# VectorE's order in an attention loop: a unit's reciprocal ahead of the next maximum, and convolution taps split three and nine

## What was changed

VectorE's instructions for the reciprocal of unit u-2 now stand ahead of the maximum of unit u, no longer behind the taps that follow it. Behind the maximum of an even unit come three taps, behind that of an odd one nine; before, six came behind each. The number of taps is the same.

```diff
+            TAPS_BESIDE = (3, 9)
             conv = {"n": 0}
...
             taps(60)
             for u in range(len(UNITS) + 2):
+                if u >= 2:
+                    w = u - 2
+                    dve.wait_ge(at["exp"], w + 1)
+                    if w >= 2:
+                        dve.wait_ge(at["norm"], w - 1)
+                    v.reciprocal(mx[:, 6 + w % 2:7 + w % 2], mx[:, 4 + w % 2:5 + w % 2]).then_inc(at["rd"], 1)
                 if u < len(UNITS):
                     x = u % 2
                     dve.wait_ge(at["s"], u + 1)
                     if u >= 2:
                         dve.wait_ge(at["nmx"], u - 1)
                     v.reduce_max(mx[:, x:x + 1], A[x][:, 0:T], AX).then_inc(at["mx"], 1)
-                    taps(6)
-                if u >= 2:
-                    w = u - 2
-                    dve.wait_ge(at["exp"], w + 1)
-                    if w >= 2:
-                        dve.wait_ge(at["norm"], w - 1)
-                    v.reciprocal(mx[:, 6 + w % 2:7 + w % 2], mx[:, 4 + w % 2:5 + w % 2]).then_inc(at["rd"], 1)
+                    taps(TAPS_BESIDE[x])
                 if u == 13:
```

## The computation

```python
def attend(q, k, v):
    s = jnp.einsum('bqhd,bkhd->bhqk', q, k).astype(jnp.float32) * MLA_SCALE
    p = jax.nn.softmax(s, axis=-1).astype(v.dtype)
    return jnp.einsum('bhqk,bkhd->bqhd', p, v)

def conformer_conv(u, conv_w, conv_b, ln_g, ln_b):
    a, gt = jnp.split(u, 2, axis=-1)
    y = a * jax.nn.sigmoid(gt)
    y = lax.conv_general_dilated(y, conv_w[:, None, :], ...) + conv_b      # 31 taps, 512 channels
    return jax.nn.silu(layer_norm(y, ln_g, ln_b))
...
    oc = attend(mla_queries(cqc, q_g, w_uq), kc, vc)
    yc = jnp.concatenate([oc.reshape(B, hc.shape[1], -1), conformer_conv(cuc, ...)], axis=-1) @ w_out
```

## The kernel as it stood

| what | before |
|---|---|
| time, median of 3 (us) | 2536.29 (2534.46 to 2539.07) |
| the profiled execution: its time, its span (us) | 2532.21, 2530.2 |
| TensorE matmul busy | 1956.2 us (77%) |
| VectorE busy | 1671.2 us (66%) |
| ScalarE busy | 1159.4 us (46%) |
| mean granted TensorE clock | 0.862 of full speed |
| attention loop, from the first scores to the last maximum (us of the span) | 105.6 to 172.7 |

### Profiler output for the unedited kernel

One profiled execution on the slowest core, in us unless ns is written; L12 is line 12 of the kernel. 1 busy time (PEld: TensorE's weight loads), 2 busy tenths in 40 slices (PEclk: granted clock), 3 DMA queues, 4 the chain that ended last, 5 costly groups with the idle time before them and its releaser, 6 DMA issues. The chain is left out here.

```text
span 2530.2 us, 31698 instructions
## 1 busy us (share of the span) xinstructions
PE 1956.2 (77%) x10844; PEld 935.4 (37%) x10844; DVE 1671.2 (66%) x4157; ACT 1159.4 (46%) x3156; POOL 891.4 (35%) x808
## 2 busy tenths in 40 slices
PE   8999877888786767777877776799997776666765
PEld 5667432443341212333333331478752221122110
DVE  1634589887667667767576867473557666666665
ACT  2342456776635444544453544412335444444444
POOL 0001334544334444444344444100114444444442
PEclk9989898888898878888989998899998877788675
DMA  9554999999999999999999999895169999999997
GB/s 369 206 192 131 411 424 418 422 403 409 425 425 427 426 425 426 426 425 426 422 416 426 426 426 427 295 373 175 73 247 412 426 426 427 426 426 427 427 427 308
DMA packets 146418, 952.22 MB, mean 376 GB/s; under 512 B 16464, under 2 KB 22096, under 8 KB 44752
## 3 DMA queue, kind: packets, MB, share of 16 engines
q0 software_dynamic: 113472, 847.30, 80.2%
q1 hardware_dynamic: 32784, 102.89, 11.1%
HBM read 949.07 MB, written 1.05 MB: 376 GB/s over the span
## 5 line engine op out<-in xcount | busy, mean ns | idle before, releaser
L1080 PE MATMUL pY<-uv,diag 64*64 64x512 f32 x6144 | 992.5, 740 | 504.7 <-ACT diag L1156 485.7
L961 POOL DMA_INDIRECT uv<-uv_dram,idx x768 | 866.5, 1128 | 1270.8 <-PE pY L1080 1027.3
L1314 DVE SCALAR_TENSOR_TENSOR uv<-uv,H 128x1024 f32<-128x1024 f32 x768 | 939.7, 1224 | 535.3 <-DMA uv<-uv_dram,idx 520.6
L1080 PEld LDWEIGHTS pY<-uv,diag 64*64 64x64 f32 x6144 | 194.2, 151 | 1132.9 <-ACT diag L1156 990.2
L1148 ACT ACTIVATE gelu<-dots 128x1 f32<-128x1 f32 x768 | 154.8, 202 | 859.4 <-DVE uv L1314 839.7
L1156 ACT ACTIVATE diag<-cst,coef 128x128 f32<-128x128 f32 x768 | 308.3, 401 | 72.1 <-ACT coef L1152 1.9
L1152 ACT ACTIVATE coef<-gelu,gate 128x1 f32<-128x1 f32 x768 | 226.3, 295 | 28.1 <-issue 0.4
L984 PE MATMUL pqs<-hT,wring 128*128 128x256 f32 x512 | 126.8, 404 | 0.7 <-ACT S L1131 0.7
L984 PEld LDWEIGHTS pqs<-hT,wring 128*128 128x128 f32 x512 | 100.6, 202 | 45.3 <-issue 31.5
L134 PE MATMUL plh<-hT,wring 128*128 128x256 f32 (+1 forms) x512 | 106.3, 368 | 3.7 <-PEq L78 3.3
L1148 ACT ACT_TABLE_LOAD x79 | 101.4, 1283 | 1.4
(11 more groups left out here) (448 smaller groups left out, 2225.3 us busy)
## 6 DMA issues: line engine op xcount, KB each, us to landing
aw<-ada_w_dram POOLq DMA_DIRECT2D x12, 2048.0 KB, 9.6
wring<-peer_q_dram SPq DMA_DIRECT2D x36, 512.0 KB, 13.5
uv<-uv_dram,idx POOLq DMA_INDIRECT x768
wring<-hg_zz_dram SPq DMA_DIRECT2D x20, 512.0 KB, 4.9
wring<-w_in_dram SPq DMA_DIRECT2D x16, 512.0 KB, 10.1
arena<-hg_zz_dram SPq DMA_DIRECT2D x16, 512.0 KB
arena<-ada_w_dram POOLq DMA_DIRECT2D x4, 2048.0 KB
h_aw<-ada_w_dram POOLq DMA_DIRECT2D x4, 2048.0 KB
```

Of the source, the lines that this page charges most:

```text
L961: nc.gpsimd.indirect_dma_start(out=uv[:, n % SLOTS, :], out_offset=None, in_=t[f"uv{l}"], in_offset=bass.IndirectOffsetOnAxis(ap=idx[:, s ...
L1080: last = nc.tensor.matmul(pY[crossed(own, half), b, half * 512:(half + 1) * 512], diag[own, n % DIAGS, own], uv[own, n % SLOTS, D + half * ...
L1314: v.scalar_tensor_tensor(out=uv[:, j, 0:D], in0=uv[:, j, 0:D], scalar=1.0, in1=H2[:, own, :], op0=ALU.mult, op1=ALU.mult, accum_out=dots[: ...
```

## Forecast, written ahead of the run

TensorE was taken to bound the front's attention, its pairs lengthened by VectorE's order; four pairs at 6.81 us save 13.6 us, 2536.3 - 13.6 = 2522.7. Expected 2523 us, between 2518 and 2531; faster by over 0.2%: 0.87.

## On the chip

Change in run time: -0.57%.

The changed kernel took 2519.19 us, median of 5 (2517.64 to 2524.61), beside 2534.53 us before, median of 5: a ratio of 0.9943, 95% interval 0.9928 to 0.9957. That is 15.3 us less by the medians, and 10.9 to 18.2 us by the interval. The profiled execution took 2517.64 us, its span is 2515.6 us. Lines move with the change: VectorE's reciprocal is now L770, its maximum L776 and its taps L740.

What follows compares the result with a forecast made beforehand.

Steps and rivals of the forecast that it cites:

- the pairs would shrink to the length of a pair without taps: Front's attention, unit 3's scores to unit 11's: four pairs at 6.81 us instead of 10.22, 27.2 us, 13.6 us less.
- the stall is paid twice: TensorE's four waits of about 1.2 us also lower its clock: 0.72 from 141 to 153 us, 1.00 in the next stretch.
- low stretches begin with one of these waits: TensorE's low-clock stretches, such as 141 to 153 us at 0.72, begin with a wait of about 1.2 us for the exponential.
- the nine taps would delay the even maximum by 1.2 us without cost: Nine taps, 3.7 us, delay VectorE's even maximum 1.2 us; turn, values' product and 1.9 us modulation before the even transposes hide it.
- The rival: Even transposes wait for three extra taps: five pairs lose 1.2 us each, clock stays low, 2542 us; slower by over 0.2%: 0.04.
- the exponential was what the late reciprocal held up: ScalarE's exponential waits for the reciprocal of two units before, behind six taps of 2.46 us; ScalarE lost 15.2 us, TensorE 4.6.
- VectorE's work, put at 6.0 us a pair, fits in: Twelve taps at 0.41 us plus about 1.1 us of maxima and reciprocals, 6.0 us, fit in a pair of 6.81 us.
- the modulation's weights keep up: Weights for the modulations, requested three pairs or about 20 us ahead, land in 9.6 us and should keep up.
- the later stages move forward as they are: Stages behind the attention keep their length, so the whole 13.6 us is saved: 2536.3 - 13.6 = 2522.7 us.

## Review

### Why the prediction was right, and where steps of it fell short

The main cause: VectorE formed the reciprocal of an attention unit's row sum only behind six taps of the convolution, 2.46 us. ScalarE waited for it, and TensorE, which sets the pace of this attention loop, stood still for 1.1 to 1.2 us in every pair of units and in two of four pairs ran on at half clock. With the reciprocal ahead of the next maximum, four pairs of units (from unit 3's scores to unit 11's, called the stretch below) took 27.27 us in the trace and not 40.88. The order alone, with six taps behind every unit as before, made the same 27.27 us and 2524.0 us beside 2535.0 before. The kernel went from 2534.5 to 2519.2 us.

- That the pairs would shrink to the length of a pair without taps, 6.81 us, 13.6 us less in all, was forecast and came: the stretch shrank by 13.61 us.
- That the stall is paid twice, in waiting and in the clock, was right, and the sizes are now known. With the old order and its waits left in place, but TensorE's idle time filled with unused matmuls, the clock was 1.00, the stretch 34.64 us and the time 2528.8 us beside 2535.0. So 40.88 - 34.64 = 6.24 us were the half clock, and 34.64 - 27.27 = 7.37 us the waits. The Trainium skill ("TensorE: Matmul & The Clock Gate", section "HAM oscillation — how this bites in real kernels") describes a loop in which a wait for a transfer, longer than the matmuls of a round, puts TensorE back to the lower clock in every round. That a pause in each round costs clock agrees with the granted 0.83 with the waits and 1.00 with them filled; that the pause is longer than the work does not hold here, where 1.1 to 1.2 us in pairs of 9.2 to 11.3 us were enough in two pairs of four.
- That low stretches begin with one of these waits was too simple: two of the four waits, at 120 and 140 us, were followed by a modulation product of 3.64 us, the others by one of 1.92 us. With waits of 2.4 us, in the old order with three and nine taps, all four were slow (3.26 to 3.64 us). Why these two of the shorter waits and not the others stays open.
- That the nine taps would delay the even maximum by 1.2 us without cost was right. It came 3.98 us behind the odd one (2.78 before), and its exponential ended about 1.8 us before TensorE needed it. The rival, that TensorE's transposes of the even unit would come to wait, did not occur. But the split was not shown to be needed either: side by side in the new order, three and nine took 2522.2 us, six and six 2523.7 us. In the old order it did harm, 2544.4 us, for there the three extra taps stood ahead of the odd reciprocal.
- That the exponential was what the late reciprocal held up was half of it. With the exponential freed by more columns for the row sums, in the old order, the time was 2531.9 us beside 2535.0, not distinguishable from before, and 9.0 of the 13.6 us stayed in the stretch: the scaling of the output waited 9.6 us for the same reciprocal, ScalarE's copy of the modulation rows stood behind it, and TensorE waited 3.5 us for that copy. The change moves the reciprocal for both readers, so the sum did not suffer.
- That VectorE's work, put at 6.0 us a pair, fits in was right: it idled 1.1 us a pair still, so its work is 5.7 us. That the modulation's weights keep up was right as well: DMA went from 245 to 356 GB/s in the stretch, and no wait for them appears.
- That the later stages move forward as they are fits, within a spread that the forecast gave no term. From the last maximum to the first gather of the expert layer it was 71.0 us before and 69.9 us after, but 72.0 us in a second trace of the changed kernel; the granted clock there was 0.93, 0.95 and 0.91. What lies behind that gather took 2,286.5 us before and 2,286.7 after, but 2,296.3 us in the second trace, so the close agreement of the first two is luck.

The forecast 2523 us lies 3.8 us above the first median and 0.8 us above the second median of the changed kernel, 2522.2 us. The saving of 13.6 us was forecast; the medians give 15.3 us (10.9 to 18.2) and, the second time, 14.6 us. The stretch was met within 0.1 us, but in the whole time an agreement within a few microseconds owes something to chance.

### What to carry to other kernels

An engine that runs in order delivers a small result as late as the filler work put ahead of it: place what another engine reads ahead of the filler, and the amount of filler then matters little while its engine still has slack. Waits of about 1 us on the pacing engine can cost nearly as much again through its clock (here 7.4 us in the waits and 6.2 us in the clock), so compare the busy time of the same instructions, not the idle time alone. Before freeing one reader of a late result, look for the others: with two readers in ScalarE's queue, freeing the first moved the wait to the second, 9.6 us of it.

### What the runs showed of the hardware

Four waits of TensorE of 1.1 to 1.2 us in 40.88 us came with a granted clock of 0.83, four of 2.3 to 2.4 us in 50.24 us with 0.77; with the shorter ones filled by three matmuls each, it was 1.00. So pauses as short as these lower the clock, and filling them with twelve unused matmuls, 1.25 us for each three, made the kernel 6.2 us faster by the medians (3.5 to 10.4 by the interval).

No effect of the 14 us on the stages behind it can be told, for they are not the same from execution to execution. From the first gather to the end, the traces of the changed kernel took 2,286.7 us in one and 2525.8 - 229.5 = 2,296.3 us in another. Ahead of the gather the length goes with the granted clock: the way from the last maximum took 72.0 us at 0.91, 71.0 at 0.93, 69.9 at 0.95, and 68.5 us at 0.98 in the run with the old order and three and nine taps. A difference of some 5 us between kernels that were not run side by side says little here; the trace of the stage that changed says more.
